# Gathering a pair's token rows with the choice matrix as the stationary operand

### What does this kernel compute?

```python
D_MODEL, N_EXPERTS, TOP_K, D_FF = 1024, 32, 4, 1024
def moe(h, ...):                        # h: 280 rows of 1024, float32
    top_v, top_i = lax.top_k(t @ w_router + b_router, TOP_K)
    gates = softmax(top_v)
    ...                                 # rows of one expert are brought together: xb
    gu = xb @ w_gate_up[ei] + b_gate_up[ei]          # 1024 -> 2048
    gate = minimum(gu[:, :D_FF], 7.0); up = clip(gu[:, D_FF:], -7.0, 7.0)
    y = ((up + 1.0) * gate * sigmoid(1.702 * gate)) @ w_down[ei] + b_down[ei]
    ...                                 # y times its gate is added to the row it came from
```

### Which lines change?

The gather swaps its operands: `pick` is now stationary and `h2` is streamed, 512 features at a time, so 6 calls of 512 columns stand in place of 24 calls of 128. The rows now come out untransposed, 128 slots by 1024 features. ScalarE copies them to SBUF (`take_rows`), TensorE turns them with eight transposes (`turn_rows`), and ScalarE copies the result to `xg` as before. For the next pair the copy stands behind the two sigmoids and the transposes behind those of the hidden rows. The rows copied lie in space that is free by then, and the counts of the semaphores are adapted.

```diff
             def gather(count):
                 pe.wait_ge(pick_ready, count)
-                for k in range(KD):
+                for u in range(2):
                     for t in range(NT):
                         n = ROWS[t]
-                        m = mm(ps[:, 6 + k // 4, P * (k % 4):P * (k % 4) + P], h2[0:n, t, P * k:P * k + P],
-                               pick[0:n, t, :, :].rearrange("p u s -> p (u s)"), start=(t == 0), stop=(t == NT - 1))
+                        m = mm(ps[:, 6 + u, :], pick[0:n, t, :, :].rearrange("p u s -> p (u s)"),
+                               h2[0:n, t, 512 * u:512 * u + 512], start=(t == 0), stop=(t == NT - 1))
                 m.then_inc(pe_gather, 1)
+            def turn_rows(count, xs):
+                pe.wait_ge(xg_ready, 2 * count - 1)
+                for k in range(KD):
+                    m = nc.tensor.transpose(ps[:, 6 + k // 4, P * (k % 4):P * (k % 4) + P],
+                                            xs[:, P * k:P * k + P], ident)
+                m.then_inc(pe_gather, 1)
...
                     m.then_inc(pe_hidT, 1)
+                if ahead:
+                    turn_rows(n + 2, xs_later)
                 for c in range(2):
...
+            def take_rows(count, xs):
+                act.wait_ge(pe_gather, 2 * count - 1)
+                copy(xs, ps[:, 6:8, :].rearrange("p b n -> p (b n)")).then_inc(xg_ready, 1)
...
                     act.activation(sgm[:, half_row], gate[:, half_row], ACT.Sigmoid, scale=ALPHA
                                    ).then_inc(sgm_ready, 1)
+                if ahead:
+                    take_rows(n + 2, xs_later)
                 act.wait_ge(pe_hidT, 2 * n + 1)
```

More of the change, by code:

```diff
@@ L207, in build @@
         hid, ye = up, gate
+        xs_first = hidT.rearrange("p j n -> p (j n)")
         final_g = at(norm2_start + SLOT + KD * P, D)
         spare = [at(take(SLOT), SLOT), at(norm2_start, SLOT), at(take(SLOT), SLOT)]
+        xs_later = spare[0][:, 0:D]
         assert norm2_start + SLOT + KD * P + D <= con0 + sum(n for _, n in FRONT)
@@ L917, in pair @@
                     gather(n + 1)
-                pe.wait_ge(xg_ready, n + 1)
+                    turn_rows(n + 1, xs_later)
+                pe.wait_ge(xg_ready, 2 * n + 2)
                 pe.wait_ge(pickg_ready, n + 1)
@@ L1010, in pair @@
                 pe.wait_ge(ye_ready, 2 * n + 2)
-                pe.wait_ge(xg_ready, n + (2 if ahead else 1))
+                pe.wait_ge(xg_ready, 2 * n + (4 if ahead else 2))
                 for u in range(2):
@@ L1020, in _ @@
             gather(1)
+            turn_rows(1, xs_first)
             pair(0, False, True, first=True)
@@ L1196, in _ @@
             act.activation(rt[:, 1, :, :], rt[:, 0, :, :], ACT.Exp).then_inc(e_top, 1)
+            def take_rows(count, xs):
+                act.wait_ge(pe_gather, 2 * count - 1)
+                copy(xs, ps[:, 6:8, :].rearrange("p b n -> p (b n)")).then_inc(xg_ready, 1)
             def take_gathered(count):
-                act.wait_ge(pe_gather, count)
+                act.wait_ge(pe_gather, 2 * count)
                 copy(xg, ps[:, 6:8, :].rearrange("p b (k s) -> p (b k) s", k=4)).then_inc(xg_ready, 1)
@@ L1204, in pair @@
                 if extra:
+                    take_rows(n + 1, xs_later)
                     take_gathered(n + 1)
@@ L1226, in _ @@
             act.wait_ge(out_small, 176)
+            take_rows(1, xs_first)
             take_gathered(1)
@@ L1598, in pair @@
                 if ahead:
-                    dve.wait_ge(pe_gather, n + 1)
+                    dve.wait_ge(pe_gather, 2 * n + 1)
                     dve.wait_ge(pe_pick, n + 1)
```

### What did one profiled run look like?

How to read it: one execution, slowest core, us unless ns; L and a number is a source line. 1 busy time by engine, 2 the same in 40 slices (tenths; PEclk the granted TensorE clock), 3 DMA queues, 4 the chain that set the end, 5 groups by cost and what they waited for, 6 DMA issues and landing times.

```text
span 1444.9 us, 15673 instructions
## 1 busy us (share of the span) xinstructions
PE 1394.6 (97%) x6385; PEld 652.2 (45%) x6385; DVE 312.6 (22%) x575; ACT 196.6 (14%) x333; POOL 84.6 (6%) x110
## 2 busy tenths in 40 slices
PE   6999999997999999999999999999999999999996
PEld 4757667645343443434343434434343434343432
DVE  2434365622021111111111112111111111111112
ACT  1134321210110101010101011110101011011101
POOL 4267200000000000000000000000000000000000
PEclk9999999996899998889999999998888999999987
DMA  9247450645668999999999999999998999999992
GB/s 313 85 147 235 129 197 0 252 149 215 238 243 339 369 371 369 373 369 371 390 354 374 363 377 400 403 390 374 370 373 369 372 389 388 376 367 373 367 375 84
DMA packets 92154, 447.61 MB, mean 310 GB/s; under 512 B 6298, under 2 KB 15942, under 8 KB 59221
## 3 DMA queue, kind: packets, MB, share of 16 engines
q1 hardware_dynamic: 85447, 427.35, 74.7%
q0 software_dynamic: 5632, 18.88, 4.2%
q10 hardware_dynamic: 1046, 0.97, 0.2%
HBM read 445.73 MB, written 1.68 MB: 310 GB/s over the span
## 4 chain that ended last, share of the span: by engine, by line
PE 94%; DVE 3%; ACT 1%; issue 1%; DMA 0%; ACTq 0%; DVEq 0%; SPq 0%
PE ps L949 33%; PE ps L997 17%; PE ps L910 10%; PE ps L960 5%; PE ps L786 4%; PE ps L970 2%; PE ps L759 2%; PE ps L1009 2%; PE ps L615 2%; PE ps L976 2%; DVE arena L1629 1%; PE ps L1017 1%; PE ps L502 1%; PE ps L633 1%; PE ps L1013 1%; PE ps L548 1%
## 5 line engine op out<-in xcount | busy, mean ns | idle before, releaser
L949 PE MATMUL ps<-arena 128*64 128x512 f32 x2048 | 481.2, 629 | 4.5 <-DVE arena L1629 4.4
L949 PEld LDWEIGHTS ps<-arena 128*64 128x64 f32 x2048 | 169.6, 145 | 312.6 <-issue 294.3
L997 PE MATMUL ps<-arena 128*64 128x512 f32 x1024 | 246.0, 642 | 1.5 <-ACT arena L1041 1.5
L1041 ACT ACTIVATE arena<-ps 128x512 f32<-128x512 f32 (+9 forms) x169 | 95.5, 583 | 515.1 <-PE ps L997 225.7
L997 PEld LDWEIGHTS ps<-arena 128*64 128x64 f32 x1024 | 76.8, 148 | 161.4 <-issue 155.1
L910 PE MATMUL ps<-arena 128*128 128x128 f32 (+1 forms) x768 | 142.7, 318 | 1.1 <-DVE arena L1591 1.1
L910 PEld LDWEIGHTS ps<-arena 128*128 128x128 f32 (+1 forms) x768 | 109.0, 195 | 44.0 <-issue 15.5
L1611 DVE TENSOR_SCALAR arena<-ps 128x512 f32<-128x512 f32 x32 | 22.1, 692 | 474.5 <-PE ps L949 474.5
L1212 ACT ACTIVATE arena<-arena 128x512 f32<-128x512 f32 x32 | 20.2, 631 | 507.6 <-DVE arena L1611 507.6
L1626 DVE TENSOR_TENSOR arena<-arena,ps 64x512 f32<-64x512 f32 x16 | 10.9, 679 | 282.3 <-PE ps L1013 282.3
L960 PE MATMUL ps<-arena 2*128 2x512 f32 x128 | 69.8, 690 | 0.0
(11 more groups left out here) (282 smaller groups left out, 881.1 us busy)
## 6 DMA issues: line engine op xcount, KB each, us to landing
arena<-in_w_gate_up SPq DMA_DIRECT2D x128, 2048.0 KB, 11.9
arena<-in_w_down SPq DMA_DIRECT2D x64, 2048.0 KB, 12.3
arena<-in_w_in SPq DMA_DIRECT2D x8, 1024.0 KB, 9.3
arena<-in_w_out SPq DMA_DIRECT2D x2, 2048.0 KB, 11.7
arena<-in_w_in SPq DMA_DIRECT2D x2, 1088.0 KB, 11.9
arena<-in_w_in SPq DMA_DIRECT2D x1, 2048.0 KB, 23.8
arena<-in_consts SPq DMA_DIRECT2D x1, 1096.0 KB, 7.8
arena<-in_w_uq SPq DMA_DIRECT2D x1, 768.0 KB, 15.0
```

What stands on the lines that cost most here:

```text
L949: m = mm(ps[SL * e:SL * e + SL, b, :], xg[:, 2 * c + kk, SL * e:SL * e + SL], w[e][:, kk, b, :], start=(c == 0 and kk == 0), stop=(c == 3 ...
L997: m = mm(ps[SL * e:SL * e + SL, u, :], hidT[:, 4 * c + kk, SL * e:SL * e + SL], w[e][:, kk, u, :], start=False, stop=(c == 1 and kk == 3), ...
L1041: return act.activation(out, in_, ACT.Copy)
```

### What were the times without the change?

| | before |
|---|---|
| median of 3 runs | 1435.75 us |
| profiled execution's span | 1444.9 us |
| TensorE busy | 1394.6 us (97%) |
| VectorE, ScalarE busy | 312.6 us (22%), 196.6 us (14%) |
| chain that ended last, by engine | PE 94%, DVE 3%, ACT 1%, DMA 0% |
| line 949, gate and up products | 481.2 us in 2048 records |
| line 997, down products | 246.0 us in 1024 records |
| line 910, gather | 142.7 us in 768 records |
| weights read | 427 MB through one queue, 74.7% of 16 engines' span |

### Did it help?

Change in run time: -5.9%.

The changed kernel took 1349.84 us (median of 4 runs, 1347.0 to 1353.11) against 1435.95 us before (median of 4 runs, 1427.12 to 1449.08): a ratio of 0.941, 95% interval 0.938 to 0.944. It is faster by 86 us.

The account below looks back on a forecast made before the run. The prediction took TensorE, busy 97% of the span, to set the end. Some 22 us from the gather's records and transposes plus 15 us from the clock, counted at one third, led to 1400 us, range 1378 to 1426.

Parts of the forecast that it names:

- the sum of 37 us: Whole predicted gain: about 22 us from the gather's changed records and transposes, plus 15 us from the clock.
- TensorE sets the end, and the gather is on the chain: Whole kernel: TensorE busy 97% of the span, the last-ending chain on it for 94%, the gather there once per pair.
- The weights' queue: Weight loading over the span: 74.7% busy, said to leave room for a few per cent.
- The direct term: Gather per pair: 8.2 us of narrow records removed, 5.4 of wide ones and 1.4 of transposes added; about 1.4 us saved.
- the two bounds worked out: Eight new transposes per pair: 1.97 us where the clock is half, about 0.9 us at full clock.
- The reason given for the narrow records' pace: Old gather: records take 0.17 us each at full clock because short streams can't hide weight loads of 195 ns.
- The clock behind the gather: Bias, hidden transposes and first down products: a dense gather may avoid the fall to 0.50, up to 3 us per pair.
- The discount: Clock term behind the gather: counted at one third, 15 us, as bias and sixteen short transposes may bring the drop back.

### Why the prediction missed a gain of this size

The prediction said 1400 us, 1378 to 1426, and faster; the kernel took 1349.84 us. The direction was right. Of the sum of 37 us, 22 for the records and 15 for the clock, both terms were too small, the clock's most of all, and a third term was missing.

**The main cause.** The kernel gained 86 us because TensorE runs less of its unchanged work at half clock, and because the gather takes less time. In the profiled runs, 95 us apart, the first is the larger part, about 56 us. Some 35 of them are the bias of the down product, the hidden transposes and the down products, which now run at 2.4 GHz where they ran in part at 1.2; some 21 are the gate and up products and their bias, where the stretches at half clock became shorter. About 38 us are the gather's and that bias's records, the transposes paid. The time at half clock among the experts went from 164 to 44 us. Half of that difference, 60 us, is what full clock gives back for records paced by the clock. The Trainium skill, in "TensorE: Matmul & The Clock Gate", section Terms, gives the same rule, the penalty as the throttled time times one minus the ratio; the trace agrees, with 60 us by the rule and 56 by the stages. Over 21 other executions of the kernel before, the mean granted clock makes 202 us at half clock on average, and over the four of the changed kernel 102, so of the 86 us between the medians an estimated 50 are the clock.

**TensorE sets the end, and the gather is on the chain: right.** The chain runs on TensorE for 93% of the span after the change as well, and the new copy on ScalarE delays nothing within the loop: TensorE's only wait for it was 1.2 us at the start. The weights' queue, 74.7% busy over the span, had room enough, but less than that figure says: within the pairs the DMA share rose from 0.92 (369 GB/s, 400 to 1300 us) to 1.00 (405 GB/s, 400 to 1200 us), while TensorE waited 0.4 us in all for weights of the down products. Whether a shorter pair would still be fed was not tried.

**The direct term, 1.4 us a pair and 22 us in all: too small.** The prediction took 8.2 us of narrow records away and put 5.4 us of wide ones and 1.4 us of transposes in their place. On the chain the gather went from 8.33 to 5.92 us, which saves 2.4 us where the sum had 2.8. The eight transposes took 0.88 us, the lower of the two bounds worked out. And the bias of the down product, which the sum left out, now starts under the end of the gather and fell from 1.62 us, where the clock was undisturbed, to 0.88. That makes 2.27 us a pair, 34 us in 15 pairs; with the first gather, 10.25 us in place of 15.07, and its transposes, 1.33 us, 38 in all.

The reason given for the narrow records' pace, weight loads of 195 ns that short streams can't hide, is not borne out. With the choice matrix streamed up to three times over, 288 columns a record on average, the added columns were not hidden: a record took 0.306 us, against 0.174 with 128 columns and 0.493 with 512. The three paces lie on one line, an estimated 0.07 us for each record and 0.83 ns for each column. Both gathers stream the same number of columns, so what the change saved is the 0.07 us of 36 records, 2.4 us. How much of the 0.07 us is the weight load is not shown.

**The clock behind the gather, "up to 3 us per pair", counted at one third: the weight failed, not the size.** This is the step that failed most. The kernel before spent 79 us at half clock behind the gate and up products, so up to 39 us were to be had; the changed kernel has no such stretch left, some 35 us show in the stages, and the sum had 15. The discount stood for the fear that the bias and sixteen short transposes would bring the fall back. They did not. With the new transposes done four times over, the kernel took 42 us more, which is the time of the added records, and no pair lost its clock behind them. In the kernel before the clock fell with the bias of the down product, whose operands have two rows, that follows the narrow gather: without that bias, the narrow gather left as it was, no low stretch (stretch at half clock) came behind it in any pair and the kernel took 1383.7 us, where the records left out account for 26 of the 53 us gained. What stands ahead of the bias matters as well, but it need not be a narrow gather: in the last pair, which has none, TensorE waited 0.8 us before the bias, and a low stretch followed in five of the six kernels with that bias. In the changed kernel the gather is dense and the bias also starts under its end; which of the two keeps the clock up was not separated.

**The width of the streams, and not the swapped operands, is what matters ahead of the bias.** With the operands swapped and the rows streamed 128 wide again the kernel took 1414.48 us, 65 above the changed one, of which some 52 are the longer gather and a bias that no longer starts under its end; low stretches came back behind 5 of the 15 gathers. With the operands left as before and the choice matrix streamed up to three times over, the gather took 108 us more, the kernel only 58, and the time at half clock behind the gate and up products fell from 79 to 31 us, though 8 of 15 pairs still had a stretch.

**The second low stretch: missing from the sum.** The clock also fell at the bias of the gate and up product, 85 us at half clock before and 44 after. The trace of the kernel before shows it (a clock of 0.51 from 1045.0 to 1051.9 us), and the prediction looked only behind the gather. About 21 us came from there. Why it shrank is not settled. No run ties it to the gather: in the kernel without the bias of the down product these stretches took 3.4 us in one pair and 6.8 in another, and with the transposes repeated some pairs had none, each time behind the same records. Where the stretch began behind the bias or under its last record it lasted 3.4 us, where it began earlier within it 6.8; before, 12 of 13 began within, after the change all 13 behind. So it seems to be a matter of when the bias falls, which any change of the pair's length moves. That is read from the traces and was not tried by a run that only shifts it.

**How far the time depends on such shifts.** With the narrow gather spread among the gate and up products the kernel was expected to win 30 us or more or to stay as it was. Three executions took 1461 to 1466 us at a mean granted clock of 0.923 to 0.927, and one 1414 us at 0.956. In the profiled one, which is of the three, a low stretch came after each of a pair's two light parts in all 16 pairs, 164 us in all. So the same instructions cost 48 us more or less as the low stretches happen to fall.

### What carries over to other kernels?

Look at the granted clock stage by stage, and not only behind the instruction that is to be changed: each stretch at half clock beside a busy TensorE is time to be won, and it is paid by the dense products that follow. Operands of two rows, alone or behind short streams, keep the engine busy in the profile and yet let the clock fall; making the streams ahead of them dense, or taking them out of the row, may be enough. Count a term of the clock by its measured stretch. In a given pair a stretch came whole or not at all, so give the two outcomes a chance each, and do not add up a third of one.

### What was not expected of the hardware?

The clock fell while TensorE was never idle: in the window from 1042.5 to 1045.0 us of the kernel before it was busy for 2.50 of 2.50 us with records of two rows, and then stood at 0.51. Among the experts low stretches came in two lengths alone, 3.4 and 6.8 us, in all seven kernels (ahead of them there were longer ones, of 23.9 to 47.8 us, in which TensorE also waited), and the same instructions were hit in one pair and spared in the next.

Transposes did not pull the clock down: 40 in a row, at 0.11 us each, were followed by full clock in all 15 pairs of the kernel that repeats them. At the start of that kernel the clock fell behind a wait, from 357.1 us on, and went from 0.50 back to 1.00 at 360.5 us with nothing but transposes running in between. The Trainium skill, in "TensorE: Matmul & The Clock Gate", section Part 4: PE-mode transpose, says that full clock does not engage for transposes, since they do not count as busy in the same way. In these runs it stayed up through them, and once came back during them, and the measurement decides.

Columns streamed under a narrow record were not free: with 384, 384, 256 and 128 columns in place of 128 each, the gather went from 8.33 to 14.67 us a pair.
